# Order of the score matmul, the transposes and the value product within a step of attention

## The edit

The block that issues the score matmul of task x, with its waits, moves from the head of TensorE's step to its end, behind the transposes of task x-9 and the value product of task x-10. The other engines' programs, the banks, the buffers and the waits of each instruction stay as they were.

```diff
--- before.py
+++ after.py
@@ -623,24 +623,6 @@
                 B = buffers[t]
                 BS, BT, BV = B.banks
                 for x in range(LAST + 1):
-                    if x < NTASK:
-                        h, br = x // 3, x % 3
-                        g, pair, half = head_at(h)
-                        if x == 0:
-                            if t == 0:
-                                pe.wait_ge(chunk_kept, len(ORDER))
-                                pe.wait_ge(cmp_kept, 2)
-                                pe.wait_ge(kdup_in, 16 * 8)
-                                pe.wait_ge(tok_kept, NT + 1)
-                            else:
-                                pe.wait_ge(q_in, 16 * t)
-                                if t == 2:
-                                    pe.wait_ge(dup2_in, 16 * 8)
-                        free(BS)
-                        keys_ = K.kcmp[half, g, :] if br == 0 else K.kdup[half, br - 1, g, 0:width(t, br)]
-                        pe.matmul(ps[:, BS, 0:width(t, br)], B.q[half, pair, :], keys_,
-                                  start=True, stop=True).then_inc(score_out, 1)
-                        held[BS] = score_kept, NTASK * t + x + 1
                     j = x - 9
                     if 0 <= j < NTASK:
                         h, br = j // 3, j % 3
@@ -670,6 +652,24 @@
                                 mm = pe.matmul(dst, K.tok[:, b, at:at + HD], B.probT[:, j % 2, b * P:(b + 1) * P],
                                                start=False, stop=(br == 2 and b == t))
                         mm.then_inc(pv_out, 1)
+                    if x < NTASK:
+                        h, br = x // 3, x % 3
+                        g, pair, half = head_at(h)
+                        if x == 0:
+                            if t == 0:
+                                pe.wait_ge(chunk_kept, len(ORDER))
+                                pe.wait_ge(cmp_kept, 2)
+                                pe.wait_ge(kdup_in, 16 * 8)
+                                pe.wait_ge(tok_kept, NT + 1)
+                            else:
+                                pe.wait_ge(q_in, 16 * t)
+                                if t == 2:
+                                    pe.wait_ge(dup2_in, 16 * 8)
+                        free(BS)
+                        keys_ = K.kcmp[half, g, :] if br == 0 else K.kdup[half, br - 1, g, 0:width(t, br)]
+                        pe.matmul(ps[:, BS, 0:width(t, br)], B.q[half, pair, :], keys_,
+                                  start=True, stop=True).then_inc(score_out, 1)
+                        held[BS] = score_kept, NTASK * t + x + 1
                     yield
                 held[BV] = attn_kept, t + 1
```

## The computation

```python
# compressed branch
s = einsum('bgrqd,bngd->bgrqn', qc, kc_blk) * scale - slopes * dist
p_cmp = masked_softmax(s, dist >= 0)
o_cmp = einsum('bgrqn,bngd->bgrqd', p_cmp, vc_blk)
...
# selected branch, and in the same form the window branch
s = einsum('bgrqd,bgqkd->bgrqk', qc, k_sel) * scale - slopes * dist
p = masked_softmax(s, dist >= 0)
o_slc = einsum('bgrqk,bgqkd->bgrqd', p, v_sel)
...
return gc[..., 0:1] * o_cmp + gc[..., 1:2] * o_slc + gc[..., 2:3] * o_win
...
# experts: 128 rows of u and of v gathered for every token
act = gelu(einsum('cd,ckd->ck', xc, u[ec]))
return einsum('ck,ckd->cd', act * gc, v[ec])
```

## Where the time went without the edit

| | before |
|---|---|
| median of 3 runs | 1836.45 us |
| lowest and highest | 1835.45 and 1843.84 us |
| profiled execution: its time, and its span | 1838.5 us, 1836.8 us |
| busy: PE, DVE, POOL, ACT | 1283.1, 1145.8, 984.7, 484.5 us |
| mean granted TensorE clock | 0.793 |
| DMA, mean over the span | 344 GB/s, 631.79 MB |
| chain that ended last | PE 43%, DMA 24%, DVE 14%, POOL 10%, issue 6%, ACT 3% |

### Profiler output for the unedited kernel

One profiled execution on the slowest core, in us unless ns is written; L12 is line 12 of the kernel. 1 busy time (PEld: TensorE's weight loads), 2 busy tenths in 40 slices (PEclk: granted clock), 3 DMA queues, 4 the chain that ended last, 5 costly groups with the idle time before them and its releaser, 6 DMA issues.

```text
span 1836.8 us, 22128 instructions
## 1 busy us (share of the span) xinstructions
PE 1283.1 (70%) x7318; PEld 788.1 (43%) x7318; DVE 1145.8 (62%) x3184; ACT 484.5 (26%) x1554; POOL 984.7 (54%) x1075
## 2 busy tenths in 40 slices
PE   6999876977888797677866796679754435443434
PEld 5888644545654453345632354366322212121001
DVE  3424327767676676587666785977666666767550
ACT  1134412453122244431122454321211111111001
POOL 3000004564555666466566666666567666777763
PEclk9999877998998897678886787688875776767556
DMA  5430228999899999899999999899999999999996
GB/s 211 137 119 1 92 102 315 332 410 359 324 403 408 392 410 378 313 384 409 407 412 410 396 406 408 315 409 403 395 409 409 409 409 399 409 409 409 408 408 219
DMA packets 175137, 631.79 MB, mean 344 GB/s; under 512 B 20145, under 2 KB 26289, under 8 KB 173617
## 3 DMA queue, kind: packets, MB, share of 16 engines
q0 software_dynamic: 147456, 536.94, 74.4%
q1 hardware_dynamic: 17696, 76.19, 11.0%
q10 hardware_dynamic: 9872, 17.26, 2.6%
HBM read 622.57 MB, written 5.64 MB: 342 GB/s over the span
## 4 chain that ended last, share of the span: by engine, by line
PE 43%; DMA 24%; DVE 14%; POOL 10%; issue 6%; ACT 3%; SPq 0%; POOLq 0%; DVEq 0%; ACTq 0%
DMA sb<-in_peer_v,sb 15%; PE ps L1036 9%; DMA sb<-in_peer_u,sb 8%; DVE sb L1858 6%; PE ps L991 5%; POOL sb L530 5%; POOL sb L519 5%; PE ps L572 4%; PE ps L733 4%; PE ps L615 4%; PE ps L641 2%; PE ps L946 1%; PE ps L670 1%; PE ps L603 1%; PE ps L725 1%
## 5 line engine op out<-in xcount | busy, mean ns | idle before, releaser
L1858 DVE CUSTOM_DVE_ANT_0 sb<-sb,ps 128x1024 f32<-128x1024 f32 x512 | 620.3, 1215 | 171.1 <-DMA sb<-in_peer_u,sb 168.8
L519 POOL DMA_INDIRECT sb<-in_peer_u,sb x512 | 486.8, 951 | 435.5 <-DVE sb L1843 255.2
L530 POOL DMA_INDIRECT sb<-in_peer_v,sb x512 | 483.6, 945 | 395.4 <-PE ps L1036 249.1
L1036 PE MATMUL ps<-sb 128*32 128x512 f32 x2048 | 369.9, 858 | 359.6 <-DMA sb<-in_peer_v,sb 359.6
L1036 PEld LDWEIGHTS ps<-sb 128*32 128x32 f32 x2048 | 72.8, 137 | 549.9 <-issue 542.3
L991 PE MATMUL ps<-sb 128*128 128x128 f32 x1024 | 148.6, 310 | 19.3 <-ACT sb L1394 13.2
L991 PEld LDWEIGHTS ps<-sb 128*128 128x128 f32 x1024 | 142.0, 223 | 27.6 <-issue 27.5
L733 PE MATMUL ps<-sb 128*128 128x128 f32 (+1 forms) x960 | 128.7, 291 | 4.1 <-DVE sb L1617 2.7
L733 PEld LDWEIGHTS ps<-sb 128*128 128x128 f32 x960 | 120.5, 204 | 19.9 <-issue 12.6
L1402 ACT ACTIVATE sb<-sb 128x32 f32<-128x32 f32 x512 | 112.8, 307 | 1.2 <-ACT sb L1394 0.2
L641 PE MATMUL ps<-sb 64*128 64x32 f32 (+4 forms) x192 | 73.3, 465 | 47.3 <-DVE sb L1587 47.0
(11 more groups left out here) (254 smaller groups left out, 1618.5 us busy)
## 6 DMA issues: line engine op xcount, KB each, us to landing
sb<-in_wq_sk SPq DMA_DIRECT2D x58, 576.0 KB, 7.7
sb<-in_w_out SPq DMA_DIRECT2D x8, 2048.0 KB, 10.5
sb<-in_w_ch SPq DMA_DIRECT2D x22, 512.0 KB, 4.4
sb<-in_w_ch ACTq DMA_DIRECT2D x20, 512.0 KB, 9.0
sb<-in_peer_u,sb POOLq DMA_INDIRECT x512, 8.9
sb<-in_peer_v,sb POOLq DMA_INDIRECT x512, 8.9
sb<-in_x SPq DMA_DIRECT2D x8, 512.0 KB, 9.4
sb<-mixed_rows SPq DMA_DIRECT2D x3, 896.0 KB
```

The lines of the kernel that those rows point to most:

```text
L519: pool.indirect_dma_start(u_ring[:, s, :], None, K.peer_u, bass.IndirectOffsetOnAxis(ap=idx[:, n % 4, j:j + 1], axis=0)).then_inc(u_in[s], 16)
L530: pool.indirect_dma_start(v_ring[:, s, :], None, K.peer_v, bass.IndirectOffsetOnAxis(ap=idxT[:, n % 4, g:g + 1], axis=0)).then_inc(v_in[s] ...
L1036: mm = pe.matmul(ps[32 * j:32 * j + 32, half, :], block[:, n % 2, 4 * j + q, :], v_ring[:, p % RING, half * 512:(half + 1) * 512], start=F ...
L1858: ttr(out=u_ring[:, s, :], in0=u_ring[:, s, :], in1=flat(ps[:, 2:4, :]), scale=1.0, scalar=0.0, op0=mul, op1=add, accum_out=z[:, n % 2, j: ...
```

## Forecast, written ahead of the run

Bounds: TensorE in the opening; TensorE, VectorE and gathers by turns in tile 1's attention; DMA in the last. Gain 7 us less 3 us, half the 4 us difference reaching the end, elsewhere 0: 1834 us forecast, range 1826 to 1843.

## Timing with the edit

About level: a run takes 0.34% more time than it did.

The kernel after the change takes 1843.48 us (median of 20 runs, 1838.82 to 1852.93) beside 1838.24 us for the kernel before (20 runs, 1832.68 to 1843.84): ratio 1.0034, 95% interval 1.0023 to 1.0046. That is slower by 5 us in the medians and 6 us by the ratio: small, but clear of the noise. The profiled execution took 1840.72 us, with a span of 1839.0 us and a mean granted clock of 0.792. It is one of the shorter ones, only 2.2 us longer than the profiled execution of before, so its trace can show no more of the loss than that at its end.

A forecast was written before the change was run, and what follows sets the result against it.

The forecast's parts named there:

- the sign of their difference: Attention of tile 1: earlier work behind TensorE's waits outweighs later scores by 4 us, of which 2 us reaches the end.
- The work behind TensorE's waits starts up to 9 x 0.8 = 7 us earlier: Attention of tile 1: transposes and value product, 0.80 us, done before each of TensorE's 9 waits for VectorE: up to 7 us.
- VectorE's waits for the score cost 4 x 0.8 = 3 us: Attention of tile 1: in VectorE's 4 waits for the score, the score comes 0.8 us later: 3 us lost.
- the sum: Attention of tile 1: 7 us earlier against 3 us later, difference 4 us, half of it, 2 us, reaching the end.
- The two later attentions, under full DMA, give 0: Attentions of tiles 2 and 3: under full DMA the change gives 0.
- The opening gives 0: Opening, tile 0, TensorE the limit: 0, since VectorE has slack between its scores and the masks of the recurrence.
- The strongest other side: Some 20 steps with VectorE close behind TensorE: score 0.8 us late, gathers stall, 16 us, for 1852 us.

## Looking back

### Why the prediction was wrong

The prediction was 1834 us, with a range of 1826 to 1843 us; the kernel took 1843.48 us, 0.34% more than before. It named the right two movements, the work that TensorE does before its waits and the score that VectorE gets later, and had the sign of their difference wrong.

**The main cause.** Of the 72 steps of attention in tiles 1 to 3 that have a score, five come right behind a chunk of the later input projection, which holds TensorE for 3.7 to 5.9 us, and have transposes in them. There VectorE already waits for the score, so whatever stands ahead of the score makes it wait longer. With the score last in those five steps, and in two more in which it moved VectorE by no more than 0.01 us, and first everywhere else, the kernel took 1842.35 us, ratio 1.0034 (interval 1.0019 to 1.0048): the same slowdown as the full change. With the score first in those steps and last in all others it took 1831.54 us, ratio 0.9959 (0.9943 to 0.9975). By the trace the score started 1.3 to 1.9 us behind the chunk's end, 7.5 us over the five steps, where before it followed at once, and VectorE's idle time ahead of its read there rose from 16.3 to 21.1 us.

**"The work behind TensorE's waits starts up to 9 x 0.8 = 7 us earlier": over twice too large, the first step that failed.** The nine waits of TensorE for VectorE in the attention of tile 1 were counted, but five of them, 14.6 us of the 19.1, stand in steps ahead of step 9, in which there are no transposes and no value product to move. The four that are left, 4.5 us, allow 4 x 0.8 = 3 us. After the change TensorE's waits in that stretch were 16.0 us, 3.1 us less.

**"VectorE's waits for the score cost 4 x 0.8 = 3 us": undersized, the second step that failed.** The count of four was right by luck: three of the four waits stand in steps 2 to 4, which have no transposes, and of the three steps of tile 1 that the change made late (10, 15 and 21) only step 10 was among the four. The price was too low. The 0.80 us of transposes and value product was read from step 10 of tile 1, which follows a chunk itself, but in the order of before. It lacked two things. First, the transposes write the PSUM bank into which the projection has just gone, so they wait for ScalarE to empty it, 0.56 to 0.65 us at each of the five steps. Before, the score stood ahead of this wait, in a bank of its own, and hid it. Second, in tile 2 the work itself is longer, 0.44 and 0.81 us. Over the five steps the score started 4.3 us behind the chunks' ends with only the transposes ahead of it, and 2.8 us with only the value product. In the full change it was 4.0 us over three steps of tile 1, where 3 us were forecast, and 3.5 us over two steps of tile 2, where nothing was. In the attention of tile 1 alone, on which the sum rested, that makes 3.1 us less of waiting for TensorE and 4.0 us of later scores for VectorE, where the sum had 7 and 3: the difference is negative already there.

The Trainium skill, "PSUM — Partial Sum Buffer", section "Engine vs sequencer instructions", says that matmuls start and complete in program order. The trace agrees: while the transposes waited 0.65 us for the bank, the score behind them, whose own bank was free, didn't start. The Trainium skill's "Perfetto Trace Analysis", section "Matmuls", advises to rotate independent matmul groups through different banks, so that one is emptied while the next runs. The order of before did just that between the projection and the score: the score started at 652.27 us while ScalarE was about to empty the projection's bank at 652.48 us.

**"The two later attentions, under full DMA, give 0": not settled.** In tile 2 the DMA share was 1.01 before, and still VectorE's reads fell behind by 4.1 us over that attention, from +4.3 to +8.5 us against the kernel before. But by the first step of tile 3 this had shrunk to +3.7 us, and in the stretch of that attention GpSimd, which starts the gathers, hardly waited for VectorE (2.4 us before the change, 0.6 us after); it waited for TensorE, 27.7 us before and 32.0 us after. How much of the delay in tile 2 reached the end isn't shown, as no run changed the order in tile 1 or tile 2 alone.

**"The work behind TensorE's waits starts earlier": right in sign, in the other steps.** Over the whole kernel TensorE's waits for VectorE fell from 47.0 to 35.6 us. With the score last only in the steps that follow no projection, and the opening as before, the kernel took 1832.83 us, ratio 0.9980 (0.9966 to 0.9994), so about 4 us came out of this. It didn't show in the attentions themselves, where VectorE's reads stayed within 1.3 us of those of before.

**"The opening gives 0": nearly right.** With the new order in the opening alone the kernel took 1834.89 us, ratio 0.9983 (0.9966 to 0.9999), a gain of 3 us whose interval all but touches zero.

**The strongest other side** named a late score at some 20 steps for 16 us. The late score was the right mechanism; it acted at five steps, and the time went up by 5 to 6 us.

**What stays open.** The parts don't add up: -0.17% for the opening, -0.20% for the other steps and +0.34% for the five steps behind a projection make -0.03%, against +0.34% measured. The first two together do add up, since the kernel with both and without the third gained 0.41%. So the late score behind a projection costs 0.34% when the other steps have it first, and 0.75% when they have it last. The gap of 0.37% is larger than the scatter of such a sum (the four half intervals, 0.17, 0.14, 0.15 and 0.12%, make 0.29% together, as the root of the sum of their squares), though not by much, so it is more likely a dependence between the steps than chance; that was not tried. How much of the loss comes by way of the granted clock is open too: in the profiles with the late score the clock was lower in part of tile 1, as the last section tells. Nor was another bank for the projection tried, which would measure the wait for the bank by time.

### What to carry to other kernels

In a software pipeline, the order within a step should be decided for each step by what stands ahead of it: where an engine comes out of a long foreign chunk late, the product for which another engine already waits goes first, and the rest goes first only where this engine would itself wait. Look at which bank the foreign chunk leaves full, and put work in another bank right behind it. Price a reordering at the steps where the consumer waits, with all waits of the work that now stands ahead, and not by the duration of that work at one step. Before a price is multiplied by a number of waits, look whether the moved work stands in those steps at all: here it stood in four of TensorE's nine waits, and in one of VectorE's four.

### What the runs showed of the hardware

The granted clock of TensorE joined in. The stretch of 290 to 365 us, in the attention of tile 1, shows it in four kernels (PE, PEld, DVE, ACT, POOL, then clock, DMA share, GB/s). The kernel before:

```profile
290.00:365.00 75.00, 64.47 (x304) 42.83 (x305) 53.02 (x194) 30.21 (x117) 34.85 (x37) 0.85 0.87 308
```

The kernel after:

```profile
290.00:365.00 75.00, 65.17 (x291) 43.56 (x291) 48.31 (x179) 28.94 (x112) 31.83 (x34) 0.81 0.82 292
```

The kernel with the score last only behind a projection:

```profile
290.00:365.00 75.00, 64.39 (x274) 42.97 (x273) 48.17 (x174) 28.09 (x108) 32.00 (x35) 0.80 0.83 292
```

The kernel with the score last in the other steps of tiles 1 to 3:

```profile
290.00:365.00 75.00, 64.21 (x303) 42.61 (x302) 52.32 (x191) 29.48 (x116) 34.67 (x37) 0.85 0.89 313
```

The two kernels with the late score behind the projection had the lower clock, 0.81 and 0.80, and 292 GB/s moved where it had been 308; with the score first there the clock was 0.85. The two kernels with only the transposes or only the value product ahead of the score lay between, at 0.83 both, with 309 and 292 GB/s. In the kernel after the change TensorE waited 0.81 us for VectorE at 337 us, and then worked from 340 to 345 us at a clock of 0.50, that is 1.2 GHz, where before it had 2.4 GHz. The stretch in the kernel after:

```profile
340.00:345.00 5.00, 5.00 (x21) 3.94 (x21) 1.66 (x5) 4.15 (x18) 2.80 (x3) 0.50 0.84 290
```

The same 16 matmuls of line 991 took 3.78 us there and 2.05 us before, and VectorE's reads fell behind by 2.5 us in that one step, step 18, which follows no projection. In the kernel with the score last only behind a projection the clock was 0.50 at another place, in 330 to 335 us, against 0.70 before, and a chunk of the projection took 6.31 us there for 5.08. These are single profiles, one for each kernel. That the late score brings the lower clock is what they suggest, and isn't shown.
